# Bias of near key tiles multiplied behind the exponential, side jobs moved, and the last two stages made one

**Profiler page.** How to read it: one execution, slowest core, us unless ns; L and a number is a source line. 1 busy time by engine, 2 the same in 40 slices (tenths; PEclk the granted TensorE clock), 3 DMA queues, 4 the chain that set the end, 5 groups by cost and what they waited for, 6 DMA issues and landing times.

```text
span 2965.1 us, 48908 instructions; the slowest of 8 cores (2953.2 to 2965.1 us)
## 1 busy us (share of the span) xinstructions
PE 2695.7 (91%) x16288; PEld 1440.7 (49%) x16288; DVE 920.9 (31%) x2230; ACT 1718.7 (58%) x1918; POOL 102.1 (3%) x185
## 2 busy tenths in 40 slices
PE   6898887878899999999999999999979987999997
PEld 3454443332333333333333333333348775888886
DVE  3564553105534322321230312120003544223322
ACT  4453442113677888888879888889953333233222
POOL 2000001001000000000000000000000000000000
PEclk9999998887999999999999999999989998999999
DMA  8888886654433321222110000000144353000100
GB/s 202 211 215 217 214 215 142 125 122 74 68 64 57 50 40 23 46 41 35 22 28 6 16 17 9 5 5 5 57 130 158 93 167 126 30 30 30 58 16 29
DMA packets 306013, 237.06 MB, mean 80 GB/s; under 512 B 193376, under 2 KB 282080, under 8 KB 296656
## 3 DMA queue, kind: packets, MB, share of 16 engines
q1 hardware_dynamic: 267584, 165.09, 20.8%
q0 software_dynamic: 29056, 63.85, 11.5%
q10 hardware_dynamic: 9136, 4.98, 0.7%
HBM read 223.22 MB, written 73.20 MB: 100 GB/s over the span
## 4 chain that ended last, share of the span: by engine, by line
PE 73%; SPq 8%; DVE 7%; DMA 5%; issue 4%; ACT 2%; POOL 1%; DVEq 0%; ACTq 0%; POOLq 0%
PE psS L933 20%; PE psO L950 17%; PE pH L1498 8%; PE pF L1516 8%; SPq L355 6%; PE psS L935 4%; PE pG L1202 4%; PE p_h L702 2%; PE pZ L1228 2%; DMA xt<-xb 2%; DVE tE L1326 1%; PE p_v L540 1%; PE psM L976 1%; PE p_q L689 1%; DMA qs_d<-qst 1%
## 5 line engine op out<-in xcount | busy, mean ns | idle before, releaser
L892 ACT ACTIVATE PT<-psS 128x1024 bf16<-128x1024 f32 x1216 | 1172.3, 1011 | 254.2 <-PE psS L935 181.5
L933 PE MATMUL psS<-QA,KT 127*128 127x512 bf16 (+1 forms) x2176 | 669.8, 379 | 3.3 <-ACT PT L892 2.3
L950 PE MATMUL psO<-PT,VAf 128*128 128x512 bf16 x2176 | 649.7, 379 | 5.9 <-DVE OT L1061 4.7
L1061 DVE CAST OT<-psO 65x512 bf16<-65x512 f32 x128 | 87.9, 687 | 918.8 <-PE psO L950 899.6
L950 PEld LDWEIGHTS psO<-PT,VAf 128*128 128x128 bf16 x2176 | 210.2, 98 | 271.7 <-issue 24.5
L933 PEld LDWEIGHTS psS<-QA,KT 127*128 127x128 bf16 (+1 forms) x2176 | 153.2, 96 | 356.1 <-issue 321.6
L1498 PE MATMUL pH<-u,W1m 128*128 128x256 bf16 x2048 | 229.0, 274 | 14.0 <-POOLq L257 14.0
L460 DVE SCALAR_TENSOR_TENSOR uT<-xt,gn,rs 128x512 bf16<-128x512 f32 x256 | 172.5, 747 | 214.0 <-ACT rs L417 204.8
L1516 PE MATMUL pF<-hid,KT 128*128 128x256 bf16 x2048 | 224.9, 273 | 0.0
L1498 PEld LDWEIGHTS pH<-u,W1m 128*128 128x128 bf16 x2048 | 201.3, 98 | 38.3 <-issue 14.2
L1516 PEld LDWEIGHTS pF<-hid,KT 128*128 128x128 bf16 x2048 | 200.4, 98 | 23.2
(11 more groups left out here) (188 smaller groups left out, 2474.4 us busy)
## 6 DMA issues: line engine op xcount, KB each, us to landing
xt<-xb SPq DMA_DIRECT2D x64, 1024.0 KB, 8.6
w_d<-w_m POOLq DMA_DIRECT2D x64, 256.0 KB, 4.8
xoE<-xT_own SPq DMA_DIRECT2D x8, 1024.0 KB, 5.9
W1m<-w_d POOLq DMA_DIRECT2D x2, 4096.0 KB, 21.2
ht_d<-xoE SPq DMA_DIRECT2D x8, 1024.0 KB, 5.1
hT<-ht_d SPq DMA_DIRECT2D x8, 1024.0 KB, 6.0
KT<-w_d POOLq DMA_DIRECT2D x2, 4096.0 KB, 13.7
out<-hT SPq DMA_DIRECT2D x8, 1024.0 KB, 4.4
```

The source lines that it names most:

```text
L892: ACT.activation(probs(ps, pi), psS[q % 2][:, 0:ps.width(pi), :].rearrange("p a c -> p (a c)"), AF.Exp).then_inc(exp_done, 1)
L933: mm = PE.matmul(psS[q % 2][:, h2, :], lhsT, rhs, start=True, stop=not biased)
L950: mm = PE.matmul(psO[ps.idx % 2][:], v, pr[:, h2 * 512:(h2 + 1) * 512], start=(i == 0), stop=(i == ps.n - 1))
L1061: DVE.tensor_copy(OT[ps.idx % NOT][0:65, :], psO[ps.idx % 2][0:65, :]).then_inc(evacuated, 1)
```

**Starting point.**

- runs of before: 2969.67, 3040.42, 3063.34 us (median 3040.42)
- profiled execution: 2966.7 us, span 2965.1 us
- TensorE, ScalarE, VectorE busy: 2695.7, 1718.7, 920.9 us
- chain that ended last: TensorE 73%, SyncE's queue 8%, VectorE 7%, DMA 5%
- DMA: 306013 packets, 237.06 MB; 193376 under 512 B

**Task.**

```python
ss = einsum('bqgrd,bgqjkd->bgrqjk', qc, kg) * scale + bias_s     # selected blocks
p_s = masked_softmax(ss, mask_s)
sw = einsum('bqgrd,bkgd->bgrqk', qc, kwc) * scale + bias_w       # window
p_w = masked_softmax(sw, mask_w)
...
y = sigmoid(gate_a) * (o_a @ w_up_nsa) + sigmoid(gate_b) * (o_b @ w_up_swa)
h = h + rms_norm(y @ w_out, norm_mix_post)
u = rms_norm(h, norm_mlp_pre)
f = square(relu(u @ w_mlp_in)) @ w_mlp_out
h = h + rms_norm(f, norm_mlp_post)
```

**Patch.** It does these things:

- Of the near tiles of the selected and the window branch, those that need no mask lose their bias product. The tables are replaced by their exponentials once, and VectorE multiplies the probabilities of those tiles with them. The tile on the diagonal and the oldest window tile keep the product.
- The value products are issued a pair later, with four buffers of probabilities for three.
- Side jobs move to other pairs, most into the long passes; the order of the six short passes changes.
- Stage A stores the keys for the compression in an order with runs of 256 B for 64 B; two copies move from ScalarE to VectorE; a memset shrinks. The compression reads an operand with a stride of four elements.
- Stages E and F become one stage with gates issued 12 products ahead, shared buffers, and parts of normalizations and stores cut finer.

```diff
+            def weights(ps, pi):
+                i = 2 * pi
+                if ps.kind == "sel" and i >= ch[ps.j].near0:
+                    return (0, i - ch[ps.j].near0, 1 if i + 2 == ps.n else 2)
+                if ps.kind == "win" and pi < 2:
+                    return ((1, 4, 1), (0, 5, 2))[pi]
+                return None
...
-                    if q >= 3:
-                        ACT.wait_ge(o_done, q - 2)
+                    if q >= 4:
+                        ACT.wait_ge(o_done, q - 3)
...
+                    if q == 0:
+                        ACT.wait_ge(tab_in, 32)
+                        ACT.activation(BS[:, 4:7], BS[:, 4:7], AF.Exp).then_inc(eb_done, 1)
+                    if q == plan.by["swa", 0, 1].last:
+                        ACT.activation(BS[:, 0:4], BS[:, 0:4], AF.Exp).then_inc(eb_done, 1)
...
-                            biased = i >= ch[j].near0
-                            bias = BS[:, i - ch[j].near0, g, :] if biased else None
+                            biased = i == ps.n - 1
+                            bias = BS[:, 7, g, :]
...
-                            biased = True
-                            bias = BW[:, g, :] if i == 0 else BS[:, i + 3, g, :]
+                            biased = i in (0, 4)
+                            bias = BW[:, g, :] if i == 0 else BS[:, 7, g, :]
...
                     PE.wait_ge(exp_done, q + 1)
+                    if weights(ps, pi):
+                        PE.wait_ge(weighted, weighted_by[q])
...
-                for ps, pi in plan.pairs:
-                    if ps.p0 + pi + 2 < len(plan.pairs):
-                        scores(ps.p0 + pi + 2)
+                for q in range(len(plan.pairs) + 1):
+                    if q + 2 < len(plan.pairs):
+                        scores(q + 2)
+                    if q == 0:
+                        continue
+                    ps, pi = plan.pairs[q - 1]
                     values(ps, pi)
...
+                def weight(q):
+                    ps, pi = plan.pairs[q]
+                    if weights(ps, pi):
+                        h2, i, n = weights(ps, pi)
+                        DVE.wait_ge(exp_done, q + 1)
+                        DVE.wait_ge(eb_done, 1 if ps.kind == "win" else 2)
+                        pt = PT[q % 4][:, 512 * h2:512 * (h2 + n)].rearrange("p (a c) -> p a c", a=n)
+                        DVE.tensor_tensor(pt, pt, BS[:, i:i + n, ps.g, :], ALU.mult).then_inc(weighted, 1)
...
                 for ps, pi in plan.pairs:
+                    if ps.p0 + pi + 1 < len(plan.pairs):
+                        weight(ps.p0 + pi + 1)
...
-                            rhs = X2[i % 2][:, jp % 8, n0 + jp // 8:n0 + jp // 8 + n]
+                            rhs = X2[i % 2][:, jp % 8 // 4, n0 + jp // 8:n0 + jp // 8 + n, jp % 4]
...
+                    DVE.wait_ge(kw_mm, tb + 1)
+                    if s == 0:
+                        if j >= 2:
+                            DVE.wait_ge(own_out[b], 96 * (j // 2))
+                        DVE.tensor_copy(kst[b][:, 0:128], p_w[:, 0:128]).then_inc(kw_copied, 1)
+                    else:
+                        DVE.tensor_copy(kst[b][:, 128:640], p_w[:]).then_inc(kw_copied, 1)
+                        DVE.wait_ge(k2_mm, j + 1)
+                        DVE.tensor_copy(k2st[b][:], p_kcn[:, 0:256]).then_inc(k2_copied, 1)
...
+            LEAD, NG = 12, 8 * NE
...
+                for n in range(LEAD):
+                    gate(n)
+                PE.wait_ge(wuo_in, 16)
+                for eb in range(NE):
+                    for fc in range(8):
+                        up(eb, fc)
+                        if 8 * eb + fc + LEAD < NG:
+                            gate(8 * eb + fc + LEAD)
+                        if eb and fc == 1:
+                            stat_z(eb - 1)
+                        if eb == 5 and fc == 1:
+                            stat_h(0)
+                    for m in range(4):
+                        z(eb, m)
```

More of the change, by code:

```diff
@@ L84, in __init__ @@
         for ps in self.passes:
-            assert ps.idx < NOT or ps.idx - NOT in self.norm_of
-            for w in [w for ws in ps.then for w in ws]:
+            for pi, w in [(pi, w) for pi, ws in enumerate(ps.then) for w in ws]:
+                if pi == ps.npair - 1:
+                    assert ps.idx < NOT or ps.idx - NOT in self.norm_of
                 if w.kind in ("norm", "fin"):
@@ L114, in block @@
         k, put = j + 1, self.put
+        c, w, s = {}, {}, {}
         if k < NOWN:
[L116 to L120, removed]
+            made = {"cmp": c, "win": w, "swa": s}
+            order = "c0 w0 s0 c1 w1 s1" if j < 0 else "c0 w0 s0 w1 s1 c1"
+            for o in order.split():
+                kind, g = {"c": "cmp", "w": "win", "s": "swa"}[o[0]], int(o[1])
+                made[kind][g] = self.run(kind, k, g, {"cmp": self.ch[k].nct, "win": 5, "swa": 2}[kind])
@@ new lines, in block @@
+            at(5, Work("norm", w[0]))
+            at(7, Work("norm", s[0]))
+            at(9, Work("pick", c[0]))
+            at(11, Work("norm", s[1]))
+            at(16, Work("norm", c[1]))
+            at(17, Work("trb", j=k, g=0))
+            at(18, Work("pick", c[1]))
+        at(21, Work("norm", S[0]))
+        if j >= 1:
+            at(22, Work("fin", j=j - 1, half=0))
+        if k < NOWN:
+            at(23, Work("norm", w[1]))
+            at(24, Work("trb", j=k, g=1))
+        if j >= 1:
+            at(26, Work("fin", j=j - 1, half=1))
@@ L527, in pe @@
                     if tb == 0:
+                        PE.wait_ge(ww_in, 16)
+                    if tb:
+                        PE.wait_ge(kw_copied, tb)
+                    c0 = 384 if s == 0 else 0
+                    for kc in range(8):
+                        mm = PE.matmul(p_w[:, 0:512 - c0], WW[:, kc, 0:128], u[:, kc, c0:512], start=(kc == 0), stop=(kc == 7))
+                    mm.then_inc(kw_mm, 1)
+                    if s == 1:
+                        PE.wait_ge(stg_done, 4 * tb + 2)
+                        for kc in range(8):
+                            mm = PE.matmul(p_kcn[:, 0:256], WW[:, kc, 128:256], u[:, kc, 256:512], start=(kc == 0), stop=(kc == 7))
+                        mm.then_inc(k2_mm, 1)
+                    if tb == 0:
                         PE.wait_ge(wv_in, 16)
-                        PE.wait_ge(ww_in, 16)
                     if tb:
@@ L608, in sp @@
                     SP.dma_start(out=uTo[:, :, 512 * ob:512 * ob + 512], in_=uo_d.ap()[:, :, 512 * ob:512 * ob + 512]).then_inc(uo_in[ob], 16)
-                for n in range(1, 32, 2):
-                    SP.wait_ge(q_copied[1], n // 2 + 1)
+                for n in range(32):
+                    SP.wait_ge(q_copied[n % 2], n // 2 + 1)
                     q_store(SP, n)
@@ L775, in stage_d @@
             oab = [sbD(f"oab{i}", [128, 512], BF16) for i in range(2)]
-            oTs = [sbD(f"oTs{i}", [128, 4, 128], BF16) for i in range(2)]
+            oTs = sbD("oTs", [128, 4, 128], BF16)
             psS = [psD(f"psS{i}", [128, 2, 512]) for i in range(2)]
@@ new lines, in stage_ef @@
+            W1m = sb1("W1m", [128, 8, 4096], BF16)
+            W2m = [KTf[:, f * S:(f + 1) * S].rearrange("p (c n) -> p c n", c=32) for f in range(2)]
+            uE = [uE0, sb1("uE1", [128, 8, EB], BF16)]
+            oE = sb1("oE", [128, 2, 4, EB], BF16)
+            GH = sb1("GH", [128, 32, EB], BF16)
+            G = GH[:].rearrange("p (s a) n -> p s a n", a=2)
+            xo = [sb1(f"xoE{i}", [128, 8, EB], F32) for i in range(2)]
+            tE = [sb1(f"tE{i}", [128, 2, EB], F32) for i in range(2)]
@@ new lines, in stage_ef @@
+            yT = sb1("yT", [128, 8, EB], BF16)
+            zT, zsq = sb1("zT", [128, 8, EB], F32), sb1("zsq", [128, 8, EB], BF16)
+            rsE, rsH = sb1("rsE", [128, EB], F32), sb1("rsH", [128, EB], F32)
+            hT0, u2 = sb1("hT0", [128, 8, EB], F32), sb1("u2", [128, 8, EB], BF16)
+            hT = [hT0, xo[0], xo[1]]
+            hid, rl = GH, [yT[:, 2 * i:2 * i + 2, :] for i in range(3)]
+            fT, fsq, hsq = zT, oE[:].rearrange("p a c n -> p (a c) n"), zsq
+            rsF = tE[0][:, 0, :]
@@ new lines, in stage_ef @@
+            LEAD, NG = 12, 8 * NE
+            pG = [ps1(f"pG{i}", [128, 2, EB]) for i in range(2)]
+            pU = [ps1(f"pU{i}", [128, 2, EB]) for i in range(2)]
+            pZ = [ps1(f"pZ{i}", [128, 2, EB]) for i in range(2)]
+            pSt, pSh = ps1("pSt"), ps1("pSh")
+            pH, pF, pSf = [pG[0], pG[1], pU[0]], [pU[1], pZ[0]], pZ[1][:].rearrange("p a n -> p (a n)")
+            xosrc = xT_own.ap().rearrange("(kc p) t -> p kc t", p=128)
+            outv = out.ap().rearrange("(c p) t -> p c t", p=128)
@@ new lines, in stage_ef @@
+            w1m_in, wuo_in = sem("w1m_in"), sem("wuo_in")
+            w2m_in = [sem("w2m_lo_in"), sem("w2m_hi_in")]
+            uE1_in, o_in, x_in = sem("uE1_in"), sem("e_o_in"), [sem(f"e_x{i}_in") for i in range(2)]
+            uE_in = [uE0_in, uE1_in]
```

(136 more changed lines are left out.)

795 lines of the change are left out of this document (305 added, 490 removed).

**After the run.** The kernel now needs 0.99% less time.

The changed kernel took 2939.69 us (median of 4 runs, 2934.91 to 3050.13) for 3005.05 us before (4 runs, 2965.24 to 3063.34). The ratio is 0.9901, 95% interval 0.9872 to 0.9930: about 1% faster.

What follows compares the result with a forecast made beforehand. Four stages run in sequence, each with its own bound; in attention TensorE and ScalarE alternate, with ScalarE limiting pairs without bias. From 2965 us it took 195 us of gains and added 20 us of costs: 2790 us, range 2730 to 2880.

Steps and rivals of the forecast that it cites:

- the term of 20 us: Compression and attention: cost set against the gains for the compression's strided operand and VectorE's queue, 20 us.
- counter-case: Multiplies queue behind VectorE's side jobs in every near group; stride doubles 56 us of hidden products; about 3035 us; slower 0.04.
- an engine a quarter busy there: Attention: the multiply, 425 ns for 512 columns, goes to VectorE, taken as a quarter busy.
- Bias products taken off: Attention: 320 of 384 BS bias products go, 127 us of TensorE; gain nearer 0.3 us a pair, some 65 us.
- the floor, as forecast: Attention: ScalarE's exponential takes 1011 ns a pair; pairs without bias are already ScalarE's, 96% busy.
- Moved side jobs and later value products: Attention: side jobs spread over long passes, value products a pair later, should hide perhaps 35 us more.
- Output stages: Output block and MLP: one fused stage returns about 55 us from 28 us lost at the seam, 14.3 and 14.0 us waits.
- Projections: Projections: the 34.7 us wait for the k2 copy goes to VectorE, a few us saved at the start; 40 us.
- the 195 us forecast: Whole kernel: summed gains of 100 us in attention, 55 us in output stages and 40 us in projections.

**Why the prediction was wrong.**

The direction was right, the size was not: 2790 us was forecast with a range of 2730 to 2880 us, and a gain of over 2% was given a chance of 0.88; about 2940 us was measured, a gain of 1%. The step that failed is the term of 20 us that the prediction set against its gains for the strided operand of the compression and for VectorE's queue. Measured alone they cost 60 us and 54 us.

The main cause of the outcome is these two costs, which eat most of what the change wins. Reading the operand of the compression's hidden products (256 products of its first layer) with neighbouring elements, and nothing else changed, took the kernel from about 2940 to 2874.6 us: the 256 products took 59.4 us for 119.7 us. Moving one side job of the attention, the normalization of a finished pass, behind a later pass, and nothing else, took the kernel to 2897.5 us: the attention fell from 1527.5 to 1473.3 us. The two were not run together.

- *The strided operand.* The prediction named a doubling of these products as part of its counter-case (about 3035 us, with a chance of 0.04 for slower), and then gave it a small weight. The trace shows the doubling: 632 ns for 380 ns each in the records, and 119.7 us for 59.4 us in all, at a granted clock of 1.00 in both. By the Trainium skill, page "Advanced Engine Details and Errata", section Memory Cachelines, SBUF has lines of 16 bytes, and at least two hits on a line are needed to absorb the latency of an access. Four bf16 elements are 8 bytes, so each line is hit twice; worked out from that rule of the Trainium skill, as an estimate, the stride would have cost nothing. The measurement differs, and it decides.
- *VectorE's queue.* The prediction took a mean ("an engine a quarter busy there") for a place in a queue. VectorE was indeed busy 12 to 60% of each 100 us of the attention after the change. But its jobs run one behind another: in chunk 12 the multiply of the second window pair started 5 us after its exponential had ended, behind the first multiply, the block scores, an evacuation and a normalization. TensorE paused 2.08 us there, and its granted clock then showed the lower of its two levels for 6.8 us. The same place holds 26.9 us of pauses in chunks 3 to 15, and 0.3 us with the normalization moved. The time at the lower level in the attention rose from 59.9 to 174.8 us; without any multiply it was 90.9 us, with the normalization moved 92.4 us. So about half of the 54 us are the pauses themselves; that the rest is the lower clock is likely but was not measured apart. The counter-case had these waits in every near group; with bias products put back in the second window pass alone the attention took 1488.7 us, so it is that pass that costs, and not the near selected tiles or the first window pass.
- *Bias products taken off, 65 us forecast* (0.3 us for each pair that loses one). Between two kernels with the same order of jobs, one with products and one with multiplies, the window passes and near pairs differ by 34 us. Of ScalarE's 181.5 us of idle time behind bias products 71.6 us stayed, behind products that the change keeps, and the idle time behind plain score products rose from 58.7 to 125.0 us. ScalarE's 1011 ns for a pair is the floor, as forecast, but only part of the pairs reach it: from one exponential to the next the median of the first two near pairs of a pass fell from 1.30 to 0.99 us, that of the third only to 1.21 us, and the last pair keeps its product. In chunk 1 the near pairs even got dearer, 15.1 to 20.8 us; they took 19.1 us with the products put back too, so most of this comes with the other edits.
- *Moved side jobs and later value products, 35 us forecast.* With the bias products put back, they made the attention 3 us shorter (1525.7 to 1522.3 us). They hide little by themselves.
- *Output stages, 55 us forecast, 28.9 us measured.* The prediction added 28 us lost around the seam between the output projection and the MLP, 14.3 us before the first gate products and 14.0 us of waiting for the weights queue. The last lies inside the first: of the 28 us that TensorE was idle from 2400 to 2500 us, 14.0 us are the wait for the weights, so it was counted twice. That wait went, and the seam gained 13 us. From 2250 to 2400 us TensorE lost 8.75 us before and nothing after. The wait before the first gate products stayed: 14.3 us before, 14.4 us after in three parts.
- *Projections, 40 us forecast, 57.7 us measured,* for another reason, so that this term came out well by luck. The prediction put it down to a copy moved to VectorE (a wait of 34.7 us). With the old layout alone put back, copies moved, the projections took 486.7 us for 495.6 us before: the copy gave at most 9 us, and 49 us came from stores in runs of 256 B for 64 B. The wait for the copy went with the copy, but TensorE then waited 60.9 us for ScalarE's squares, 36.3 us before; the time went only with the longer runs. By the Trainium skill, page "DMA: Bandwidth & Descriptors", section Specifications, transfers under 512 B do not reach line rate. The trace agrees in direction, with 217 GB/s before and 245 GB/s after between 100 and 400 us, though stores in runs of 64 B and of 256 B are both under that size.

The gains by themselves are 57.7 us in the projections, 52.4 us in the attention (1525.7 to 1473.3 us, with the normalization moved), 28.9 us in the output stages and 7.3 us around the hidden products, 146 us for the 195 us forecast. The two costs are 114 us for the 20 us forecast. So of the 143 us by which the profiled span of 2933.3 us missed 2790 us, 49 us are gains that were smaller, and 94 us are the costs.

**What to carry to other kernels.**

When work moves to an engine that is mostly idle, read what stands ahead of it in that engine's queue at the moment its result is needed, not the engine's mean: here a 2 us job in the wrong place cost 54 us over 14 chunks. Before a wait and a stretch go into one sum, see whether the wait lies inside the stretch: the forecast counted 14 us twice. A layout that makes a store cheaper must be priced at the reader too: the longer runs won 49 us in the projections, and the stride that they left in the operand of 256 products lost 60 us. A large edit whose net is small can hold large parts of both signs; a table by stretch finds them before any experiment.

**What the runs showed of the hardware.**

- A moving operand with a stride of four bf16 elements made 256 of TensorE's products of 511 or 512 columns take 119.7 us, against 59.4 us with neighbouring elements, at a granted clock of 1.00; the weight loads beside them took 116 ns for 98 ns.
- After a pause of 2.08 us in a short pass, TensorE's granted clock showed the lower level (1.2 for 2.4 GHz) for 6.8 us; in the 14 us from 1516 us its mean was 0.76, while the kernel without multiplies held 1.00 over the like passes (1516 to 1526 us). The job of 2 us that made such pauses cost 3.9 us a chunk (54.2 us over the 14 chunks that have it).
- With stores in runs of 64 B the DMA engines moved 217 GB/s at a busy share of 0.86 between 100 and 400 us (215 GB/s at 0.86 with that layout alone put back), and with runs of 256 B 245 GB/s at 0.92.
